# Encoder trunk with forgetting attention: which engine empties the value banks, and where the fill projections stand

## What was changed

Four things are changed, all in attention. VectorE now empties every value bank of every head with two copies (denominators into `xr`, values into `rx`); ScalarE did one or both copies for query tiles 0 and 1, and in tiles 2 and 3 VectorE took reciprocal and product straight from the bank. All heads are now divided by pairs (two half-width reciprocals over 128 partitions, one product). The fourth tile's scale and shift go from ScalarE to VectorE, with its products at every other step. And the list of projections is no longer spread in three parts (tile 0, tile 1, tiles 2 and 3, evenly by steps in each) but as one list over all 320 steps, in proportion to 180 + width of a step.

```diff
@@ -146,23 +146,29 @@
 COST = {"v": 4, "k": 8, "q": 8, "p2": 8, "cum": 1, "pool": 1}
 
 
+def step_weight(n):
+
+    g, _, j = STEPS[n]
+    return 180 + 512 - max(0, j * 128 - g * TT)
+
+
 def fill_plan():
 
     quota, ends = [], []
-    for part, gs in enumerate(((0,), (1,), (2, 3))):
-        items = fill_items(part)
-        steps = sum(1 for g, _, _ in STEPS if g in gs)
-        total = sum(COST[i[0]] for i in items)
-        done, at, left = 0, 0, list(items)
-        for n in range(steps):
-            target = total * (n + 1) // steps
-            quota.append(target - done)
-            done = target
-            here = []
-            while left and at + COST[left[0][0]] <= done:
-                at += COST[left[0][0]]
-                here.append(left.pop(0))
-            ends.append(here)
+    left = [item for part in range(3) for item in fill_items(part)]
+    total = sum(COST[i[0]] for i in left)
+    whole = sum(step_weight(n) for n in range(len(STEPS)))
+    done, at, weight = 0, 0, 0
+    for n in range(len(STEPS)):
+        weight += step_weight(n)
+        target = total * weight // whole
+        quota.append(target - done)
+        done = target
+        here = []
+        while left and at + COST[left[0][0]] <= done:
+            at += COST[left[0][0]]
+            here.append(left.pop(0))
+        ends.append(here)
     return quota, ends
 
 
...
@@ -605,6 +612,8 @@
                     if (l, t) == (0, 0):
                         e.wait_ge(h_ready.sem, h_ready[0, "p1", 0, KD - 2])
                         e.wait_ge(h0_ready.sem, h0_ready[KD - 1])
+                    elif t == 3:
+                        e.wait_ge(h3_ready.sem, h3_ready[l, KD - 1])
                     else:
                         e.wait_ge(h_ready.sem, h_ready[l, "p1", t, KD - 1])
                 s = ring_slot(("v", l))
@@ -738,10 +747,7 @@
                 mm.then_inc(full, 1)
                 out, full = next_bank(("b", l, c, t, b), of)
                 if c == 0 and b == 0:
-                    if t < 2:
-                        e.wait_ge(att_ready.sem, att_ready[l, t, 3])
-                    else:
-                        e.wait_ge(*banks.released(("o", l, t, 7)))
+                    e.wait_ge(att_ready.sem, att_ready[l, t, 3])
                 if c == 0 and b == 1:
                     e.wait_ge(*banks.released(("pool", l, 1, t)))
                     e.wait_ge(*banks.released(("p2", l, 1, t, 3)))
@@ -874,7 +880,7 @@
                         e.wait_ge(*banks.filled(last_x_stats[0]))
                     if (what, t) == ("f1", 0):
 
-                        e.wait_ge(h_ready.sem, h_ready[nl, "p1", 3, KD - 1])
+                        e.wait_ge(h3_ready.sem, h3_ready[nl, KD - 1])
                     last_x_stats[0] = ("st", nl, what, t)
                     if what == "p1" and nl > 0 and t % 2 == 0:
 
@@ -966,7 +972,7 @@
                         e.wait_ge(*banks.filled(("g", nl, KD - 1, 1 if t < 2 else 3, 2)))
                     elif nl > 0:
                         e.wait_ge(*banks.filled(("f1", nl - 1, t // 2, 63)))
-                src = late_products[:, k % 4, :] if (what, t) == ("p1", 3) else xr[:, k % 2, :]
+                src = xr[:, k % 2, :]
                 if (nl, what, t) == (0, "p1", 0):
                     src = xsl[:, 0, k, :]
                     if k == 0:
@@ -1026,30 +1032,6 @@
                 e.wait_ge(*banks.filled(("s", l, n)))
                 e.activation(out=PT[:, n % 8, off:TT], in_=ps[n % 3][:, off:TT], func=AF.Exp,
                              bias=bias_sb[:, g, h, j:j + 1], scale=0.125).then_inc(banks.release(("s", l, n)), 1)
-
-            def take_sums(l, g, h):
-
-
-                pr = slice(h % 2 * 64, h % 2 * 64 + 64)
-                lr = slice((1 - h % 2) * 64, (1 - h % 2) * 64 + 64)
-                key = ("o", l, g, h)
-                slot = h // 2 % 2
-                if (g, h) == (0, 0):
-
-                    e.wait_ge(h_ready.sem, h_ready[l, "p1", 2, KD - 1])
-                elif (g, h) == (0, 2):
-
-                    e.wait_ge(xr_ready.sem, xr_ready[l, "p1", 3, KD - 1])
-                if h >= 4:
-                    e.wait_ge(att_ready.sem, att_ready[l, g, h // 2 - 2])
-                elif g > 0:
-                    e.wait_ge(att_ready.sem, att_ready[l, g - 1, h // 2 + 2])
-                e.wait_ge(*banks.filled(key))
-                e.activation(out=xr[pr, slot, :], in_=ps[banks.at(key)][lr, :], func=AF.Copy).then_inc(
-                    sums_ready.sem, sums_ready.mark((l, g, h)))
-                if g == 0:
-                    e.activation(out=rx[pr, slot, :], in_=ps[banks.at(key)][pr, :], func=AF.Copy).then_inc(
-                        banks.release(key), 1)
 
             def conv_pool(l, c, t, n):
 
@@ -1079,12 +1061,9 @@
                              scale=vec_sb[:, l, V_PSCALE + c:V_PSCALE + c + 1]).then_inc(banks.release(key), 1)
 
             def attention(l):
-                heads = {n + 2 + LAG: i for i, n in HEAD_END.items()}
                 for n in range(len(STEPS) + 2):
                     if n < len(STEPS):
                         probabilities(l, n)
-                    if n < KD:
-                        modulate(l, "p1", 3, n)
 
                     for item in ENDS[n - 2] if n >= 2 else ():
                         if item[:1] + item[2:] == ("v", 3, 0):
@@ -1093,8 +1072,6 @@
                             conv_pool(l, *item[1:])
                         elif item[0] == "pool":
                             pooled(l, *item[1:])
-                    if n in heads and heads[n] < 16:
-                        take_sums(l, heads[n] // 8, heads[n] % 8)
 
             def silu_c(n):
 
@@ -1289,7 +1266,7 @@
                     return
                 if (what, t) == ("p1", 3):
                     if k >= 4:
-                        e.wait_ge(h_ready.sem, h_ready[nl, what, t, k - 4])
+                        e.wait_ge(h3_ready.sem, h3_ready[nl, k - 4])
                     e.tensor_tensor(out=late_products[:, k % 4, :], in0=src[:, k, :], in1=rx[:, 1, :],
                                     op=ALU.mult).then_inc(xr_ready.sem, xr_ready.mark((nl, what, t, k)))
                     return
@@ -1298,6 +1275,13 @@
                 products[k % 2] = (nl, what, t, k)
                 e.tensor_tensor(out=xr[:, k % 2, :], in0=src[:, k, :], in1=rx[:, t % 2, :],
                                 op=ALU.mult).then_inc(xr_ready.sem, xr_ready.mark((nl, what, t, k)))
+
+            def shift_late(l, k):
+
+                e.wait_ge(xr_ready.sem, xr_ready[l, "p1", 3, k])
+                e.tensor_scalar(out=H[:, 3, k, :], in0=late_products[:, k % 4, :], scalar1=der[:, l, k:k + 1],
+                                scalar2=mod_sb[:, l, k:k + 1], op0=ALU.mult, op1=ALU.add).then_inc(
+                    h3_ready.sem, h3_ready.mark((l, k)))
 
             def residual(l, what, t, k):
                 gcol0 = 8 if what == "mix" else 24
@@ -1345,7 +1329,7 @@
                         e.wait_ge(h_ready.sem, h_ready[0, "p1", 1, KD - 1])
                     else:
                         e.wait_ge(x_out[3].sem, x_out[3][l - 1, "ff"])
-                        e.wait_ge(h_ready.sem, h_ready[l, "p1", 3, KD - 1])
+                        e.wait_ge(h3_ready.sem, h3_ready[l, KD - 1])
                 e.wait_ge(*banks.filled(key))
                 e.tensor_copy(out=qT[0:64, t, c, :], in_=ps[banks.at(key)][0:64, :]).then_inc(
                     qhalf_ready.sem, qhalf_ready.mark(key))
@@ -1391,18 +1375,26 @@
                 if i == 8:
                     attention_bias(l, t)
 
+            def take_head(l, g, h):
+
+                pr = slice(h % 2 * 64, h % 2 * 64 + 64)
+                lr = slice((1 - h % 2) * 64, (1 - h % 2) * 64 + 64)
+                key = ("o", l, g, h)
+                slot = h // 2 % 2
+                if (g, h) == (0, 0):
+                    e.wait_ge(h_ready.sem, h_ready[l, "p1", 2, KD - 1])
+                e.wait_ge(*banks.filled(key))
+                e.tensor_copy(out=xr[pr, slot, :], in_=ps[banks.at(key)][lr, :]).then_inc(
+                    sums_ready.sem, sums_ready.mark((l, g, h)))
+                e.tensor_copy(out=rx[pr, slot, :], in_=ps[banks.at(key)][pr, :]).then_inc(banks.release(key), 1)
+
             def divide_pair(l, g, h, part):
 
                 slot = h // 2 % 2
                 key = ("o", l, g, h)
                 cols = slice(part * TT // 2, (part + 1) * TT // 2)
-                if g == 1 and part == 0:
-                    pr = slice(h % 2 * 64, h % 2 * 64 + 64)
+                if part == 0:
                     e.wait_ge(sums_ready.sem, sums_ready[l, g, h])
-                    e.tensor_copy(out=rx[pr, slot, :], in_=ps[banks.at(key)][pr, :]).then_inc(banks.release(key), 1)
-                if h % 2 == 0:
-                    return
-                if part == 0:
                     e.wait_ge(*banks.released(("o", l, g, h - 1)))
                     e.wait_ge(*banks.released(key))
```

(35 more changed lines are left out.)

## What the kernel has to compute

```python
D_MODEL, BATCH, SEQ, DEPTH, A_HEADS, A_HEAD_DIM = 1024, 8, 2048, 2, 8, 64

def forgetting_attention(q, k, v, f_logit):        # swept in 128-query blocks over the causal prefix
    ...
    cum_f = jnp.cumsum(log_f, axis=1).transpose(0, 2, 1)
    ...
        logits = jnp.einsum('bhqd,bhkd->bhqk', qb, kb).astype(jnp.float32) * scale
        logits = logits + cum_f[:, :, qs:qe, None] - cum_f[:, :, None, :qe]
        ...
        p = jax.nn.softmax(logits, axis=-1).astype(v.dtype)
        outs.append(jnp.einsum('bhqk,bhkd->bhqd', p, vb))
    ...

def hybrid_layer(x, c, ...):
    ...
    h = rmsnorm(x, g_mix_pre) * (1.0 + scale_m[:, None]) + shift_m[:, None]
    z = h @ w_in
    ...
    br_a = forgetting_attention(q.reshape(heads), k.reshape(heads), v.reshape(heads), fl + b_f)
    br_b = pool_mixer(pu, w_pool, pool_scale)
    br_c = short_conv(ch, cb, cc, conv_w)
    gates = jax.nn.sigmoid(gl).reshape(b, s, N_BRANCH, d)
    merged = gates[:, :, 0] * (br_a @ wa) + gates[:, :, 1] * (br_b @ wb) + gates[:, :, 2] * (br_c @ wc)
    x = x + gate_m[:, None] * rmsnorm(merged @ w_out, g_mix_post)
    h2 = rmsnorm(x, g_ff_pre) * (1.0 + scale_f[:, None]) + shift_f[:, None]
    y2 = jnp.square(jax.nn.relu(h2 @ w_ff1)) @ w_ff2
    return x + gate_f[:, None] * rmsnorm(y2, g_ff_post)
```

## The kernel as it stood

| | before |
|---|---|
| median of 2 runs | 2099.79 us (2098.63 to 2100.95) |
| the profiled execution | 2099.01 us, span of its slowest core 2097.5 us |
| TensorE (PE) matmuls busy | 2025.4 us, 97% of the span |
| VectorE (DVE) busy | 1159.0 us, 55% |
| ScalarE (ACT) busy | 1047.6 us, 50% |
| GpSimd (POOL) busy | 247.2 us, 12% |
| granted TensorE clock, slowest core | 0.995 of full |
| the exponentials, line 1027, x640 | 361.6 us, mean 634 ns of a full one |
| DVE reciprocal of 64x512 from PSUM, line 1423, x32 | 107.2 us, mean 3351 ns |
| DVE product for the fourth tile, line 1293, 128x512 | 684 ns |
| DVE scaling of 128x512 by a column, line 1449 | 487 ns |
| DVE eviction of a value unit, lines 1329 and 1331, 128x256 | 423 and 416 ns |

### Profiler output for the unedited kernel

How to read it: one execution, slowest core, us unless ns; L and a number is a source line. 1 busy time by engine, 2 the same in 40 slices (tenths; PEclk the granted TensorE clock), 3 DMA queues, 4 the chain that set the end, 5 groups by cost and what they waited for, 6 DMA issues and landing times.

```text
span 2097.5 us, 31852 instructions; the slowest of 8 cores (2091.6 to 2097.5 us)
## 1 busy us (share of the span) xinstructions
PE 2025.4 (97%) x9954; PEld 959.6 (46%) x9954; DVE 1159.0 (55%) x1737; ACT 1047.6 (50%) x1807; POOL 247.2 (12%) x470
## 2 busy tenths in 40 slices
PE   2999999999999999999999999999999999999997
PEld 1554444444444444444454544444444444444445
DVE  1577766787578400751057786666657761045215
ACT  2789994222586311552138999722237752123212
POOL 5032331000000000000022323200000000000000
PEclk9999999999999999999999999999999999999999
DMA  9412105666366444584431301333543553349333
GB/s 181 126 16 47 22 1 91 107 95 102 100 141 151 73 79 81 111 191 81 74 88 41 53 10 21 64 68 73 93 116 101 121 118 71 74 99 222 74 70 98
DMA packets 28463, 185.84 MB, mean 89 GB/s; under 512 B 3728, under 2 KB 5904, under 8 KB 9744
## 3 DMA queue, kind: packets, MB, share of 16 engines
q0 software_dynamic: 18928, 130.13, 36.4%
q1 hardware_dynamic: 9376, 53.69, 7.3%
HBM read 282.47 MB, written 25.17 MB: 147 GB/s over the span
## 4 chain that ended last, share of the span: by engine, by line
PE 87%; DVE 4%; issue 3%; ACT 3%; DMA 2%; POOL 1%; DVEq 0%; ACTq 0%; POOLq 0%
PE ps L777 21%; PE ps L788 20%; PE ps L736 15%; PE ps L697 5%; PE ps L751 5%; PE ps L712 5%; PE ps L646 5%; PE ps L766 5%; PE ps L636 3%; DMA ring<-w_v 2%; PE ps L614 2%; PE ps L562 1%; DVE Y L1313 1%; PE ps L596 0%; ACT sqx L888 0%
## 5 line engine op out<-in xcount | busy, mean ns | idle before, releaser
L777 PE MATMUL ps<-H,ring 128*128 128x512 bf16 x2048 | 448.0, 380 | 0.0
L788 PE MATMUL ps<-M,ring 128*128 128x512 bf16 x1952 | 422.9, 379 | 0.0
L1027 ACT ACTIVATE X<-ps,bias_sb 128x512 bf16<-128x512 f32 (+3 forms) x640 | 361.6, 634 | 23.9 <-PE ps L697 19.1
L736 PE MATMUL ps<-H,ring 128*128 128x512 bf16 x1536 | 364.1, 380 | 2.2 <-DVE M L1426 2.1
L777 PEld LDWEIGHTS ps<-H,ring 128*128 128x128 bf16 x2048 | 200.8, 98 | 242.7 <-issue 4.5
L788 PEld LDWEIGHTS ps<-M,ring 128*128 128x128 bf16 x1952 | 191.0, 98 | 230.3
L1114 ACT ACTIVATE Y<-ps 128x512 f32<-128x512 f32 x192 | 114.4, 597 | 301.2 <-PE ps L736 301.2
L736 PEld LDWEIGHTS ps<-H,ring 128*128 128x128 bf16 x1536 | 150.4, 98 | 184.0 <-issue 4.4
L982 ACT ACTIVATE Y<-ps 128x512 f32<-128x512 f32 x97 | 57.9, 596 | 345.6 <-PE ps L788 344.9
L712 PE MATMUL ps<-X,M 128*128 128x512 bf16 (+3 forms) x640 | 221.1, 347 | 4.4 <-POOL X L1783 4.3
L1531 DVE TENSOR_TENSOR Y<-ps,Y 128x512 f32<-128x512 f32 x192 | 132.1, 690 | 98.9 <-ACT Y L1114 96.2
(11 more groups left out here) (164 smaller groups left out, 2208.2 us busy)
## 6 DMA issues: line engine op xcount, KB each, us to landing
ring<-w_tiles POOLq DMA_DIRECT2D x92, 1024.0 KB, 9.8
X<-w_ada POOLq DMA_DIRECT2D x20, 1024.0 KB, 10.0
xmix<-M SPq DMA_DIRECT2D x4, 2048.0 KB, 9.8
xff<-X SPq DMA_DIRECT2D x4, 2048.0 KB, 7.0
X<-xmix SPq DMA_DIRECT2D x4, 2048.0 KB, 13.8
Y<-xT POOLq DMA_DIRECT2D x4, 1024.0 KB, 31.0
X<-xT SPq DMA_DIRECT2D x2, 2048.0 KB, 13.1
M<-xT SPq DMA_DIRECT2D x2, 2048.0 KB, 10.9
```

Source lines behind the costliest of these rows:

```text
L736: mm = e.matmul(out[:], lhsT=k8(s)[:, k, b * 128:(b + 1) * 128], rhs=H[:, t, k, :], start=k == 0, stop=k == KD - 1)
L777: mm = e.matmul(out[:], lhsT=k8(s)[:, k, cc * 128:(cc + 1) * 128], rhs=H[:, hf * 2 + tl, k, :], start=k == 0, stop=k == KD - 1)
L788: mm = e.matmul(out[:], lhsT=k32(s)[:, kc, :], rhs=aT(kc, tl), start=kc == 0, stop=kc == 31)
L1027: e.activation(out=PT[:, n % 8, off:TT], in_=ps[n % 3][:, off:TT], func=AF.Exp, bias=bias_sb[:, g, h, j:j + 1], scale=0.125).then_inc(bank ...
```

## Forecast, written ahead of the run

It took VectorE to hold tiles 0 and 1 and TensorE to bound tiles 2 and 3: about 76 + 157 = 233 us a layer against 224, 9 more, 18 in two layers; forecast 2118 us, range 2100 to 2134.

## On the chip

The kernel now needs 1.4% more time.

| | before | after |
|---|---|---|
| ratio of the times | | 1.0141 (95% interval 1.0126 to 1.0156) |
| median | 2099.59 us | 2131.16 us |
| span of the profiled execution's slowest core | 2097.5 us | 2123.1 us |
| VectorE busy | 1159.0 us | 1182.2 us |
| ScalarE busy | 1047.6 us | 1023.3 us |

The kernel became slower by 1.4%, 29.6 us.

What follows compares the result with a forecast made beforehand.

Steps and rivals of the forecast that it cites:

- the main mechanism: Attention: VectorE holds tiles 0 and 1 as long; 14 us of matmuls move to tiles 2 and 3, bound by TensorE.
- two terms of the sum: Per layer of attention: tiles 0 and 1 about 76 us, tiles 2 and 3 157, together 233 against 224.
- That ScalarE is not the engine that is full in tiles 0 and 1: ScalarE loses 24 copies and 8 scalings per layer, all in tiles 0 and 1, where it is not full.
- That dividing by pairs in tiles 2 and 3 is off the bound: Tiles 2 and 3: 3.35 us reciprocals give way to pairs at 2 x 1.73 us, off the bound.
- The step that was short, tiles 0 and 1: Tiles 0 and 1: roughly 35 and 45 us before; 75 to 80 us after, about 76 in the layer's sum.
- the sum had VectorE busy for 75 us with about 3 of gaps: Tiles 0 and 1: VectorE about 41 us in each, less 7 draining later, plus gaps, near 78 us.
- The step that was short, tiles 2 and 3: Tiles 2 and 3: roughly 144 us before, plus 14 us of TensorE work, 156 us at its pace, 157 in the sum.
- 37 + 89 units: Projections in tiles 0 and 1: the list by width puts 37 + 89 of 458 units there instead of 194.
- The pace of 0.213 us: TensorE's time for a full 512-column matmul away from attention, 94 in 20 us; tile 3 already runs at it.
- The way to the other side: If banks hide VectorE's backlog, tiles 0 and 1 take 66 us, 157 behind; the layer saves 2 us: 2096 us.

## Looking back

### Why the prediction was right, and where its sum was short

It forecast 2118 us, 18 us or 0.9% slower, within 2100 to 2134; measured were 1.4%, 29.6 us. The direction and the main mechanism held, two terms of the sum were too small. Times of tiles and layers below are of the first layer of one core. A query tile is a quarter of the queries; a layer's attention takes the four, 0 to 3, one after the other. The list is the order in which matmuls of other projections are put between attention's.

**The main cause.** The new list takes 73 matmuls of a layer out of query tiles 0 and 1 and puts them into tiles 2 and 3, where TensorE has no room: it was busy for 144.4 of the 146.2 us there. Tiles 2 and 3 went from 146.2 to 162.2 us; with the old list put back into the changed kernel they took 147.1 us, and with the new list alone in the kernel before 161.0. Tiles 0 and 1, which lost that work, took 76.8 us after 77.3, as VectorE, which now empties all the banks, holds them: it is busy for 70.4 of the 76.8 us, TensorE waits 10.2 us for its copies, and with its reciprocals there cut from 256 to 16 columns (division left out) they fell to 66.2 us while tiles 2 and 3 took 161.1. The loss needs both halves of the change to be explained: the list costs 15 us in tiles 2 and 3, and VectorE's new work takes back 4.0 of the 4.5 us that the list alone had saved in tiles 0 and 1.

**Neither half is harmless.** The prediction put the loss on the two together. Each half alone loses too: the list alone 10.3 us a layer (kernel 1.0093), VectorE's new work with the old list 12.3 us (kernel 1.0121), both 15.5 us. They add up to less than 22.6 because they overlap: in tiles 0 and 1 VectorE's extra work costs 4.0 us with the new list and 11.4 with the old. So putting the old list back does not repair the kernel. It saves 3.2 us a layer, and the two kernels' intervals overlap (1.0126 to 1.0156 and 1.0101 to 1.0142).

**That ScalarE is not the engine that is full in tiles 0 and 1: nearly right.** In the kernel before, ScalarE was busy for 70.2 of the 77.3 us in tiles 0 and 1, TensorE for 74.3. The change took 18 us from ScalarE there and the tiles became 0.5 us shorter. With the new list alone ScalarE does hold tile 0 (27.11 of 29.3 us, and TensorE waits 9.1 us in the two tiles for its exponentials). So once the list had left, its relief could have been worth something; moving the work to VectorE made the two tiles 4.0 us longer instead. A relief that loads no other engine was not run.

**That dividing by pairs in tiles 2 and 3 is off the bound: right.** VectorE's busy time there fell by 7 us with the old list, and the tiles took 147.1 instead of 146.2 us.

**The step that was short, tiles 0 and 1.** The prediction read 35 + 45 = 80 us for before from counts in 10 us windows and so forecast 4 us off for 76 us after. The 76 was met (76.8), the 80 was not: cut at the tiles' own starts it is 31.6 + 45.7 = 77.3 us, and the prediction's own count, 10 steps in 10 us, gives 32 and not 35 us for the 32 steps of tile 0. Of the 4 us hoped for, 0.5 came. That 76 was met is in part luck: the sum had VectorE busy for 75 us with about 3 of gaps, and it was busy for 70.4 with 6.4 idle.

**The step that was short, tiles 2 and 3.** Forecast were 13 us more (144 to 157), measured 16 (146.2 to 162.2). The list accounts for 15 of them, and 1 is the rest of the change. (The prediction's 37 + 89 units left in tiles 0 and 1 are 37 + 88 by the kernel's own list, which changes nothing.) TensorE's busy time makes 14.3 of the 16, and idle time, on which the sum had nothing, 1.7. The pace of 0.213 us was also a little low, as a window counts a matmul at its edge twice: in the trace full matmuls start 0.215 to 0.216 us apart. The Trainium skill, "TensorE: Matmul & The Clock Gate", section "Wait — 56ns, not 53.3ns?", gives 215.7 ns from start to start for 512 columns at the full clock, and this trace agrees.

**The way to the other side would not have won.** The prediction's strongest case for a gain was tiles 0 and 1 at 66 us with 157 behind them, 2096 us; these two are 223 us, 1 us a layer under its 224, which gives 2098. With the short reciprocals tiles 0 and 1 did take 66.2 us, but with 161.1 behind them, and the kernel was at 1.0018 (0.9988 to 1.0048), no gain.

**Not foreseen, and small: the clock.** TensorE sat idle for up to 5.9 us in tile 0 for VectorE's copies, and the granted clock then fell to its 1.2 GHz level for a time (0.50 of full from 121 to 127 us). On three of the eight cores it fell once more in tile 1 of the first layer; there the tile took 47.3 us (at a mean clock of 0.96 on the core shown), and 45.8 us on the five others, so a fall costs about 1.5 us where it reaches that tile. The same page of the Trainium skill, section "What's actually happening", has these two levels as all that there are in this gate and idleness as what lowers it; the trace's 0.66 over 10 us is an average of the two. Outside attention cores 0 to 3 also show stretches at 0.81, in the kernel before too (589.5 to 595.5 us of core 3, for one), which the change does not bring.

**What was given back.** Outside attention the changed kernel's profile is 5 us shorter (25.6 us more in all, 30.8 in attention). Part of it is a wait of 2.1 us at the first gates for the last head's division, which is gone. Another part, on this core alone, is the clock: behind the second layer's attention it was 0.62 from 1349.5 to 1354.0 us before and 1.00 after, about 1.7 us as an estimate from these rows. The rest was not traced.

### What to carry to other kernels

Before filler work is spread by the width of steps, ask of each stage which engine ends it, and which would end it once the work has left. Before the change TensorE was the busiest in the stage that gave work away, with ScalarE 4 us behind it; so little could come back there (an estimate: 77.3 less ScalarE's 70.2, 7 us), while in a stage that TensorE holds the work costs all of its time. Here 0.5 us came back for 16 paid, 4.5 for 14.8 with the new list alone, and 11.1 for 14.9 when VectorE's divisions were short as well. And an engine's share over the kernel (VectorE 55%) doesn't say that it has room: in the stage that received the copies it was 72% busy before and 92% after, in order, with 1.7 us instructions ahead of the 0.7 us copies that another engine waited for.

### What the runs showed of the hardware

VectorE's reciprocal takes its time by columns, not by partitions: 64x512 from PSUM took 3.35 us, 128x256 from SBUF 1.73 us and 128x16 0.23 us. That is 6.5 to 6.8 ns a column for the two large ones, though both hold as many elements, where a copy of 64x512 out of PSUM took 0.69 us. So two heads on 128 partitions halve its cost. The gain was real in the reciprocals (of a layer: 16 x 3.35 + 16 x 1.73 = 81 us before, 32 x 1.73 = 55 after), but the copies cost more than it gave: 64 of 0.69 us, 44 us a layer, where VectorE had 8 of 0.68, 5 us. In tiles 2 and 3 the pairs paid for their copies (VectorE 7 us less busy with the old list); in tiles 0 and 1, which had been divided by pairs before, the copies that ScalarE gave up were an addition.

GpSimd's window sums also get in the way of its masks: in tile 3 of the changed kernel a 1.27 us sum stood ahead of three masks, and a value matmul waited 1.39 us for one. Such waits came twice in that tile, 1.9 us in all; the kernel before had two as well, 2.1 us in all, so they are no part of the change.
